# The order of the input projections around the first convolution, and TensorE products of constants at the start

## The chip, the cores and the metric

The kernel runs as one program on the 8 cores of one Trainium2 chip. Each core has its own part of the tokens and all weights, and no core waits for another. The metric is the device time of the slowest core in microseconds (us).

## The reference, cut to what matters

One layer of a decoder: a mixer with two groups of heads, then a squared-ReLU MLP, both added to the input, then a last RMSNorm.

```python
def mixer(h, conv_hist, pool_hist, pos0, w_in, ...):
    proj = jnp.einsum('btd,de->bte', h, w_in)          # 2048 -> 3 x 1024
    a, gate, xb = proj[..., :C], proj[..., C:2*C], proj[..., 2*C:]
    u = a * jax.nn.sigmoid(gate)
    c = depthwise_causal_conv(concat([conv_hist, u]), w_dw, b_dw)   # 31 taps
    c = jax.nn.silu(head_layernorm(c, ln_g, ln_b))      # heads of 128 channels
    p = multiscale_pool(pool_hist, xb, pos0, w_pool, pool_scale)    # windows 2, 4, 8, 16
    y = jnp.einsum('bte,ed->btd', concat([c, p]), w_out)
x = x + mixer(rmsnorm(x)); x = x + sq_relu_mlp(rmsnorm(x)); out = rmsnorm(x)
```

The convolution and the pooling also return their last inputs as new states.

## The kernel before

A core has 1118 token columns (30 of halo, 1024 of a prompt, 64 of samples), with the channels on the 128 partitions. The columns are cut in three blocks `tb`: 0 and 1 with 512 columns, 2 with the last 94. Everything is written out by hand: each engine has its own function, in which its instructions stand in program order with semaphore waits, and nothing is reordered.

The names. `("g", j)`, `("a", j)` and `("x", j)` are the projections of 128 channels for gate, value and pooling input; each needs one block of `w_in` (1 MB of floats, cast to 512 KB in the ring of 9 slots) and, per column block, 16 products on TensorE (`proj`, L493). Below they are called g3, a3, x6 and so on. `("cv", j)` is the convolution of 128 channels (`conv`, L562): 96 products with 32-row results, whose moving operands are the four arrays `R[0..3]`. `("ln", j)` is the head normalisation of that result (L569, L571), `("pm", i)` the product of the pooling (L586).

The start. SyncE loads `xs0` (block 0 of the input, 8 chunks), `xs2`, and after the weights of the fourth projection `xs1` (block 1). ScalarE and VectorE convert the chunks (L734, L953) and square and sum them (L747, L947). TensorE first does the five projections of `FIRST` (g0, g1, a0, a1, g2) for block 0: the first, L523, chunk by chunk as the input comes, the others from L493. Then it does block 2, then block 1 chunk by chunk for all five (L543). Sums over the channels for RMSNorm are products with ones (L500). VectorE reads a gate result with `gate` (L977), ScalarE applies the sigmoid (L752), GpSimd multiplies (L418) and VectorE multiplies with the value in `glu` (L987, L990) into `U`. From then on the table `MAIN` sets the order on all engines.

From `U` to the convolution. When u of channel block j is complete, SyncE copies it four times within SBUF into `R[0..3]` (`load_r`, L358, 400 KB each). There is one set of R, so these four copies for block j+1 also wait until convolution j is done. SyncE also loads the pooling history (`load_xhist`, L347), in the order of `MAIN`, and waits there until an earlier pooling has been finished (L1037). GpSimd issues all weight loads (`load_w`, L408) and the convolution history (`load_hist`, uch), each with its wait in program order; after the wait `eng.wait_ge(s_r, 64)`, for the first set of R, it issues a burst of them.

PSUM has 8 banks, given to the units in turn. `FREE` says for each unit which read of the bank's last user TensorE has to await; `RANK` counts the reads of VectorE and ScalarE in their order of issue.

Of the kernel before, what the change touches and what calls it, by code (L numbers as in the profile page):

```python
# [26 lines left out]
NR = 9  # L27
# [7 lines left out]
def bc(ap, dims):  # L35
# [7 lines left out]
PASSES = [(0, 320), (320, 288), (608, 256), (864, 224)]  # L43

FIRST = [("g", 0), ("g", 1), ("a", 0), ("a", 1), ("g", 2)]
MAIN = [("a", 2), ("x", 7), ("cv", 0), ("x", 6), ("ln", 0), ("g", 3), ("a", 3), ("cv", 1), ("pm", 3), ("g", 4), ("ln", 1),
# [3 lines left out]
SS_FIRST = {2: 0, 3: 2}  # L50
CHUNKS = FIRST + [it for it in MAIN if it[0] in "gax"]
ROW = {"a": 0, "g": CC, "x": 2 * CC}
GATE_ORDER = [(0, 0), (1, 0), (2, 0), (0, 2), (1, 2), (2, 2), (0, 1), (1, 1), (2, 1)] + [(j, tb) for j in range(3, 8) for tb in range(3)]
# [2 lines left out]
def build():  # L56
# [25 lines left out]
    with contextlib.ExitStack() as st:  # L82
# [92 lines left out]
        def bank(b, n=512):  # L175
            return psum[:, b, 0:n]
# [4 lines left out]
        held, count, cursor = {}, {"act": 0, "dve": 0}, [0]  # L181

        def rank(name, engine):
            count[engine] += 1
            RANK[name] = count[engine]
            return engine, count[engine]
# [207 lines left out]
        def gpsimd_program():  # L394
            eng = nc.gpsimd

            def load_w(b):
                if b < BLK_WO:
                    kind, j = CHUNKS[b]
                    src = win_d[b]  # L400
                elif b < BLK_UP:
                    src = wout_d[b - BLK_WO]
                else:
                    g, i = divmod(b - BLK_UP, 16)
                    src = wup_d[8 * g + i] if i < 8 else wdn_d[8 * g + i - 8]
                if AFTER[b] is not None:
                    eng.wait_ge(s_unit, AFTER[b])
                eng.dma_start(out=RING[SLOT[b]], in_=src).then_inc(s_w[SLOT[b]], 16)  # L408

            def load_hist(j):  # L410
                if j >= 3:
                    eng.wait_ge(s_r, 64 * (j - 2))
                eng.dma_start(out=U[j % 3][:, PC:PC + NSEQ * 34], in_=uch_d[j]).then_inc(s_hist[j % 3], 16)

            def sig_times_rs(j, tb):
                c0, n = TB[tb]
                eng.wait_ge(s_sig, GI[(j, tb)])
                eng.tensor_tensor(out=SIG[j % 2][:, c0:c0 + n], in0=SIG[j % 2][:, c0:c0 + n], in1=RSB[:, c0:c0 + n], op=ALU.mult  # L418
                                  ).then_inc(s_sgr, 1)

            load_w(0)
            eng.memset(onesf, 1.0).then_inc(s_const, 1)
            eng.memset(onesb, 1.0 / 128.0).then_inc(s_const, 1)
            eng.memset(EPSC, EPS).then_inc(s_const, 1)
            for s in range(3):
                eng.memset(U[s][:, PC + NSEQ * 34:UW], 0.0).then_inc(s_const, 1)
            eng.wait_ge(s_x0[4], 16)
            load_w(1)
            eng.wait_ge(s_x0[5], 16)
            load_w(2)  # L430
            eng.wait_ge(s_x0[7], 16)
            load_w(3)
            load_w(4)
            for j, tb in GATE_ORDER[:3]:
                sig_times_rs(j, tb)
            eng.wait_ge(s_x1[4], 16)
            load_hist(0)
            load_hist(1)
            load_w(5)
            eng.wait_ge(s_x1[6], 16)  # L440
            load_w(6)
            load_w(7)
            for j, tb in GATE_ORDER[3:6]:
                sig_times_rs(j, tb)
            load_w(8)
            load_hist(2)
            load_w(NR)
            load_w(NR + 1)
            for j, tb in GATE_ORDER[6:9]:
                sig_times_rs(j, tb)  # L450
            eng.wait_ge(s_r, 64)
            for n in range(2, 5):
                load_w(NR + n)
            eng.dma_start(out=WP, in_=wpool_d.rearrange("p (g k d) -> p g k d", g=4, k=2)).then_inc(s_wp, 16)
            n = 5
            for kind, j in MAIN:
                if kind == "g":
                    for tb in range(3):
                        sig_times_rs(j, tb)
                if kind in "gax":  # L460
                    load_w(NR + n)
                    n += 1
                if kind == "cv" and j + 3 < 8:
                    load_hist(j + 3)
            for b in range(NR + n, 168):
                load_w(b)

            for k, (c0, n) in enumerate(PASSES):
                for i in range(1, PAIRS[k]):
                    eng.wait_ge(s_sq, SQ7(k, i))  # L470
                    if SUM7(k, i) > 1:
                        eng.wait_ge(s_sum7, SUM7(k, i) - 1)
                    acc = ACC7[k % 2][:, :, 0:n]
                    eng.tensor_tensor(out=acc, in0=acc, in1=RR7[SLOT7[(k, i)]][:, :, 0:n], op=ALU.add).then_inc(s_sum7, 1)  # L474

        def tensor_program():
# [8 lines left out]
            def weights(b):  # L485
                eng.wait_ge(s_w[SLOT[b]], LOADS[b])
                return SLOT[b]
# [25 lines left out]

            eng.wait_ge(s_const, 6)

            slot = weights(0)
            b = begin((FIRST[0][0], FIRST[0][1], 0))
            for c in range(16):
                if c % 2 == 0:
                    eng.wait_ge(s_hta, c // 2 + 1)  # L520
                else:
                    eng.wait_ge(s_htd, c // 2 + 1)
                ins = eng.matmul(bank(b), W16[slot][:, c, :], HT[:, c, 0:512], start=(c == 0), stop=(c == 15))  # L523
            ins.then_inc(s_unit, 1)
            for n in range(1, 5):
                kind, j = FIRST[n]
                proj((kind, j, 0), weights(n), 0)
                if n in SS_FIRST:
                    sum_squares(0, SS_FIRST[n], ACCA, 15 if n == 2 else 19)
# [403 lines left out]
        def vector_program():  # L933
# [16 lines left out]
            def convert(tb, src, s_in, i):  # L950
                c = 2 * i + 1
                eng.wait_ge(s_in[i], 16)
                eng.tensor_scalar(out=HT[:, c, 512 * tb:512 * tb + 512], in0=src[:, c, :], scalar1=GV[:, 0, c:c + 1],  # L953
                                  scalar2=None, op0=ALU.mult).then_inc(s_htd, 1)
# [125 lines left out]
            prepare_last()  # L1080
            gate(0, 0)
            gate(1, 0)
            convert(1, XS1, s_x1, 0)
            glu(0, 0)
            glu(1, 0)
            gate(2, 0)
            for i in range(1, 8):
                convert(1, XS1, s_x1, i)
                if i == 2:
                    gate(0, 2)  # L1090
                    gate(1, 2)
                if i == 5:
                    glu(0, 2)
                    glu(1, 2)
                if i == 6:
                    gate(2, 2)
                add_squares(1, (1,) if i == 1 else (2 * i - 2, 2 * i - 1))
# [247 lines left out]
```

## Time and profile before

| | |
|---|---|
| median of 3 runs | 1307.41 us (1306.89 to 1307.77) |
| profiled execution | 1309.67 us |
| span of its slowest core, core 2 | 1308.6 us |
| spans of the 8 cores | 1302.7 to 1308.6 us |
| TensorE busy | 1265.9 us, 97% of the span |
| VectorE, ScalarE, GpSimd busy | 682.2, 412.0, 158.9 us |

The span runs from the first to the last instruction on a core. Times in the rows count from the span's start, and all rows are of core 2 where no other core is named. A row of the timeline gives start, duration, engine, line, operation and count of a run of instructions, and in brackets the idle time of the engine before it with what ended it. An engine name with a q is its queue of DMA issues.

### The profile page before, as it was taken

To read this page: it belongs to the slowest core of one execution; us is meant where nothing else is said; L and a number is where in the kernel's file an instruction comes from. 1 tells how busy PE (TensorE), PEld (TensorE's weight loads), DVE (VectorE), ACT (ScalarE), POOL (GpSimd) and SP (SyncE) were. 2 spreads that over 40 slices of the span, in tenths; PEclk is the share of its full clock that TensorE was granted. 3 is DMA by queue.
4 is the path that set the end of the run, shared out by engine and by line. 5 is a ranking of instruction groups with operands and counts; after the bars stand their busy time and mean duration, and the time that the engine had idled before them with its cause. 6 is when DMAs were issued, how large, how long until landed. Compare 5 with 4: busy or idle time off the path is not lost.

```text
span 1308.6 us, 26097 instructions; the slowest of 8 cores (1302.7 to 1308.6 us)
## 1 busy us (share of the span) xinstructions
PE 1265.9 (97%) x9544; PEld 767.9 (59%) x9544; DVE 682.2 (52%) x1085; ACT 412.0 (31%) x698; POOL 158.9 (12%) x236
## 2 busy tenths in 40 slices
PE   4989999999999999999999999999999999999996
PEld 1444545444444446854874684586477468548785
DVE  4647666644335576534644544553464455346356
ACT  4624564564332100410330140042024004103575
POOL 1222112000000000000000000000000000000263
PEclk9999999999999999999999999999999999999998
DMA  9978785687218434444443444444344444444525
GB/s 209 219 132 186 160 163 106 125 249 163 47 33 158 78 67 74 89 73 74 82 82 65 81 78 72 78 78 83 68 77 86 66 76 86 76 71 81 97 82 194
DMA packets 43786, 136.12 MB, mean 104 GB/s; under 512 B 4576, under 2 KB 14944, under 8 KB 43104
## 3 DMA queue, kind: packets, MB, share of 16 engines
q0 software_dynamic: 25488, 89.73, 39.8%
q1 hardware_dynamic: 18176, 44.73, 12.1%
q8 instruction: 81, 1.33, 0.4%
q14 instruction: 41, 0.34, 0.1%
HBM read 201.37 MB, written 12.11 MB: 163 GB/s over the span
## 4 chain that ended last, share of the span: by engine, by line
PE 91%; DMA 2%; issue 2%; DVE 2%; ACT 1%; SPq 1%; POOL 0%; DVEq 0%; ACTq 0%; POOLq 0%
PE psum L681 35%; PE psum L630 28%; PE psum L493 10%; PE psum L607 9%; PE psum L667 5%; PE psum L562 2%; PE psum L543 1%; DMA arena<-xs 1%; DMA arena<-w_in 1%; DMA arena<-arena 1%; PE psum L586 1%; DVE arena L1249 0%; DVE arena L1031 0%; DVE arena L1037 0%; ACT arena L919 0%
## 5 line engine op out<-in xcount | busy, mean ns | idle before, releaser
L681 PE MATMUL psum<-arena 128*128 128x512 bf16 (+5 forms) x3200 | 474.3, 311 | 1.9 <-ACT arena L728 1.2
L681 PEld LDWEIGHTS psum<-arena 128*128 128x128 bf16 x3200 | 251.8, 98 | 224.5 <-issue 3.5
L630 PE MATMUL psum<-arena 128*128 128x272 bf16 x3136 | 365.5, 279 | 0.8
L630 PEld LDWEIGHTS psum<-arena 128*128 128x128 bf16 x3136 | 305.9, 98 | 58.6 <-issue 2.7
L1139 DVE TENSOR_TENSOR arena<-psum,arena 128x512 f32<-128x512 f32 (+1 forms) x384 | 192.6, 532 | 268.6 <-PE psum L681 215.7
L493 PE MATMUL psum<-arena 128*128 128x512 bf16 (+1 forms) x1056 | 166.8, 318 | 3.5 <-DMA arena<-w_in 2.4
L876 ACT ACTIVATE arena<-psum 128x272 f32<-128x272 f32 x56 | 22.3, 398 | 417.1 <-PE psum L630 401.0
L493 PEld LDWEIGHTS psum<-arena 128*128 128x128 bf16 x1056 | 83.2, 98 | 86.7 <-issue 9.0
L607 PE MATMUL psum<-arena 128*128 128x512 bf16 (+1 forms) x768 | 118.1, 317 | 0.4 <-ACT arena L838 0.4
L885 ACT ACTIVATE arena<-psum 128x544 f32<-128x544 f32 x56 | 35.0, 625 | 201.1 <-DVE arena L1224 201.1
L607 PEld LDWEIGHTS psum<-arena 128*128 128x128 bf16 x768 | 57.6, 98 | 61.0 <-issue 0.5
L408 POOL DMA_DIRECT2D arena<-w_up x64 | 33.8, 529 | 422.8 <-PE psum L681 280.0
L408 POOL DMA_DIRECT2D arena<-w_down x64 | 33.7, 531 | 412.0 <-PE psum L630 250.5
L1224 DVE TENSOR_TENSOR arena<-arena,psum 128x544 f32<-128x544 f32 x56 | 40.4, 721 | 70.0 <-PE psum L630 70.0
L894 ACT ACTIVATE arena<-arena 128x1088 bf16<-128x1088 f32 x56 | 62.2, 1111 | 8.5 <-ACT arena L889 0.4
L667 PE MATMUL psum<-arena 128*128 128x512 bf16 (+1 forms) x384 | 59.5, 317 | 0.0
L947 DVE TENSOR_TENSOR arena<-arena 128x512 f32<-128x512 f32 (+1 forms) x75 | 44.9, 598 | 17.9 <-ACT arena L852 13.2
L1215 DVE TENSOR_TENSOR arena<-psum,arena 128x272 f32<-128x272 f32 x56 | 24.7, 442 | 53.4 <-PE psum L630 53.4
L860 ACT ACTIVATE arena<-arena 128x512 bf16<-128x512 f32 (+1 forms) x48 | 28.4, 591 | 65.6 <-DVE arena L1139 65.6
L1228 DVE TENSOR_TENSOR arena<-psum,arena 128x544 f32<-128x544 f32 x56 | 40.6, 725 | 15.2 <-PE psum L630 15.1
L667 PEld LDWEIGHTS psum<-arena 128*128 128x128 bf16 x384 | 28.9, 98 | 30.9 <-issue 1.1
L474 POOL TENSOR_TENSOR arena<-arena 128x640 f32<-128x640 f32 (+3 forms) x25 | 38.3, 1532 | 27.0 <-ACT arena L913 25.8
(83 smaller groups left out, 848.5 us busy)
## 6 DMA issues: line engine op xcount, KB each, us to landing
arena<-w_up POOLq DMA_DIRECT2D x64, 512.0 KB, 5.1
arena<-w_down POOLq DMA_DIRECT2D x64, 512.0 KB, 5.2
arena<-arena SPq DMA_DIRECT2D x32, 400.0 KB, 6.9
arena<-w_in POOLq DMA_DIRECT2D x24, 512.0 KB, 9.7
arena<-xr SPq DMA_DIRECT2D x4, 2176.0 KB, 12.2
arena<-xs SPq DMA_DIRECT2D x16, 512.0 KB, 11.6
arena<-w_out POOLq DMA_DIRECT2D x16, 512.0 KB, 6.5
y<-arena SPq DMA_DIRECT2D x4, 640.0 KB, 3.2
```

What stands on the lines that cost most here:

```text
L408: eng.dma_start(out=RING[SLOT[b]], in_=src).then_inc(s_w[SLOT[b]], 16)
L474: eng.tensor_tensor(out=acc, in0=acc, in1=RR7[SLOT7[(k, i)]][:, :, 0:n], op=ALU.add).then_inc(s_sum7, 1)
L493: ins = eng.matmul(bank(b, n), W16[slot][:, c, :], HT[:, c, c0:c0 + n], start=(c == 0), stop=(c == 15))
L607: ins = eng.matmul(bank(b, n), W16[slot][:, c, :], HC[:, c, c0:c0 + n], start=(first and c == chunks[0]), stop=(last and c == chunks[-1]))
L630: ins = eng.matmul(bank(b, SUB), lhs[:, c, :], rhs[:, c, :], start=(first and c == 0), stop=(c == 7), skip_group_check=not first)
L667: ins = eng.matmul(bank(b, n), W16[slot][:, c, :], H2T[:, c, c0:c0 + n], start=(c == 0), stop=(c == 15))
L681: ins = eng.matmul(bank(b, n), lhs, ATP[f // 2][:, f % 2, c0:c0 + n], start=(f == 0), stop=(f == 7))
L894: eng.activation(out=out, in_=z.rearrange("p (c h) t -> p c h t", c=2), func=AF.Square).then_inc(s_at, 1)
L947: eng.tensor_tensor(out=dst, in0=dst, in1=src, op=ALU.add).then_inc(s_acc, 1)
L1139: eng.tensor_tensor(out=X1[d][:, c0:c0 + n], in0=bank(b, n), in1=X1[d][:, c0:c0 + n], op=ALU.add).then_inc(s_read["dve"], 1)
L1224: eng.tensor_tensor(out=ef, in0=ef, in1=psum[:, bp:bp + 2, 0:SUB], op=ALU.subtract).then_inc(s_read["dve"], 1)
L1228: eng.tensor_tensor(out=z[:, 0:4:3, :], in0=psum[:, br:br + 2, 0:SUB], in1=ef, op=ALU.add).then_inc(s_read["dve"], 1)
```

## The change

It has five parts.

1. In `MAIN`, x6 moves ahead of cv0, and g3 ahead of ln0.
2. TensorE gets products of a constant tile with itself into bank 7 (`warm`): 28 before the first projection, one after each even chunk and four after each odd one within it (none after the last chunk), and 8 after it.
3. VectorE's two reads of the block-2 gates of g0 and g1, `gate(0, 2)` and `gate(1, 2)`, move from among the conversions of block 1 to right behind `gate(1, 0)`, ahead of the first of these conversions.
4. The table `FIRST_READS` gives those reads their new ranks.
5. GpSimd issues the weight loads of ring blocks 9 and 10 (a3 and g4) behind the wait for the first R, not ahead of it.

```diff
-MAIN = [("a", 2), ("x", 7), ("cv", 0), ("x", 6), ("ln", 0), ("g", 3), ("a", 3), ("cv", 1), ("pm", 3), ("g", 4), ("ln", 1),
+MAIN = [("a", 2), ("x", 7), ("x", 6), ("cv", 0), ("g", 3), ("ln", 0), ("a", 3), ("cv", 1), ("pm", 3), ("g", 4), ("ln", 1),
...
+            if name in FIRST_READS:
+                RANK[name] = FIRST_READS.index(name) + 1
+                count[engine] = len(FIRST_READS)
+                return engine, RANK[name]
...
             load_hist(2)
-            load_w(NR)
-            load_w(NR + 1)
             for j, tb in GATE_ORDER[6:9]:
                 sig_times_rs(j, tb)
             eng.wait_ge(s_r, 64)
-            for n in range(2, 5):
+            for n in range(5):
                 load_w(NR + n)
...
+            def warm(n):
+                for _ in range(n):
+                    eng.matmul(bank(7), onesb, bc(onesb, [[0, 4], [1, 128]]), start=True, stop=True)
+
+            warm(28)
             slot = weights(0)
...
                 ins = eng.matmul(bank(b), W16[slot][:, c, :], HT[:, c, 0:512], start=(c == 0), stop=(c == 15))
+                if c < 15:
+                    warm(4 if c % 2 else 1)
             ins.then_inc(s_unit, 1)
+            warm(8)
...
             gate(0, 0)
             gate(1, 0)
+            gate(0, 2)
+            gate(1, 2)
             convert(1, XS1, s_x1, 0)
...
-                if i == 2:
-                    gate(0, 2)
-                    gate(1, 2)
```

The lines of the changed file stand a few to twelve further down, so the rows of before and after are shown apart. First TensorE from the second projection of `MAIN` (x7) to the normalisation of channel block 0. Before: x7, cv0 (32-row results), x6, ln0.

```order
L493 MATMUL psum<-arena 128x512 x32
L493 MATMUL psum<-arena 128x94 x16
L562 MATMUL psum<-arena 32x512 x64
L562 MATMUL psum<-arena 32x64 x32
L493 MATMUL psum<-arena 128x512 x32
L493 MATMUL psum<-arena 128x94 x16
L569 MATMUL psum<-arena 128x512
```

Now: x7, x6, cv0, g3, ln0.

```order
L497 MATMUL psum<-arena 128x512 x32
L497 MATMUL psum<-arena 128x94 x16
L497 MATMUL psum<-arena 128x512 x32
L497 MATMUL psum<-arena 128x94 x16
L574 MATMUL psum<-arena 32x512 x64
L574 MATMUL psum<-arena 32x64 x32
L497 MATMUL psum<-arena 128x512 x32
L497 MATMUL psum<-arena 128x94 x16
L581 MATMUL psum<-arena 128x512
```

Between u0 and cv0 there are now three projections and not two; between cv0 and cv1 there are two (g3, a3) and not three (x6, g3, a3).

Second GpSimd, from the last loads ahead of the sigmoid products of block 1 to the next products. Before:

```order
L413 DMA arena<-uch 128x544
L408 DMA arena<-w_in 128x2048 [waits unit_done] x2
L418 TENSOR_TENSOR arena<-arena 128x512 [waits sigmoid] x3
L408 DMA arena<-w_in 128x2048 [waits r_in,unit_done]
L408 DMA arena<-w_in 128x2048 [waits unit_done] x2
L454 DMA arena<-w_pool 128x2048
L408 DMA arena<-w_in 128x2048 [waits unit_done] x2
L413 DMA arena<-uch 128x544 [waits r_in]
L408 DMA arena<-w_in 128x2048 [waits unit_done]
```

Now:

```order
L419 DMA arena<-uch 128x544
L424 TENSOR_TENSOR arena<-arena 128x512 [waits sigmoid] x3
L414 DMA arena<-w_in 128x2048 [waits r_in,unit_done]
L414 DMA arena<-w_in 128x2048 [waits unit_done] x4
L458 DMA arena<-w_pool 128x2048
L414 DMA arena<-w_in 128x2048 [waits unit_done] x3
L419 DMA arena<-uch 128x544 [waits r_in]
```

The two loads ahead of the products are gone, and the burst behind the wait for R (r_in) has eight weight loads and w_pool, and then the history, where it had five, w_pool and the history.

Third SyncE, whose copies from arena to arena are those of R. Before:

```order
L358 DMA arena<-arena 128x1x1600 [waits dve_read_bank,u_done]
L358 DMA arena<-arena 128x1x1600 x3
L358 DMA arena<-arena 128x1x1600 [waits dve_read_bank,u_done,unit_done]
L358 DMA arena<-arena 128x1x1600 x3
L347 DMA arena<-xph 128x304 [waits pool_done]
```

Now:

```order
L364 DMA arena<-arena 128x1x1600 [waits dve_read_bank,u_done]
L364 DMA arena<-arena 128x1x1600 x3
L353 DMA arena<-xph 128x304 [waits pool_done]
L364 DMA arena<-arena 128x1x1600 [waits dve_read_bank,u_done,unit_done]
L364 DMA arena<-arena 128x1x1600 x3
```

The load of the pooling history, with its wait for the finished pooling of x7, has moved ahead of the second set of R.

## Rows read from the trace of the kernel before

**Rows 1.** The page, busy time and share of each engine.

```profile
PE 1265.9 (97%) x9544; PEld 767.9 (59%) x9544; DVE 682.2 (52%) x1085; ACT 412.0 (31%) x698; POOL 158.9 (12%) x236
```

**Rows 2.** Span and mean granted TensorE clock of core 0.

```profile
core 0: 1305.8 us, clock 0.996
```

**Rows 3.** Timeline of TensorE, core 2, 12 to 123 us.

```profile
12.80 1.94 PE L523 MATMUL psum<-arena 128*128 128x512 bf16 x4 [12.80 <-DMA arena<-w_in]
...
23.68 1.01 PE L523 MATMUL psum<-arena 128*128 128x512 bf16 x2 [0.80 <-ACT arena L734]
27.13 9.58 PE L493 MATMUL psum<-arena 128*128 128x512 bf16 x32 [2.44 <-DMA arena<-w_in]
...
41.04 6.97 PE L493 MATMUL psum<-arena 128*128 128x512 bf16 x96
...
51.78 18.47 PE L543 MATMUL psum<-arena 128*128 128x512 bf16 x77 [3.12 <-DVE arena L977]
70.09 1.02 PE L500 MATMUL psum<-arena 128*128 128x512 f32 x2
70.95 15.32 PE L493 MATMUL psum<-arena 128*128 128x512 bf16 x96
89.79 5.66 PE L562 MATMUL psum<-arena 128*32 128x512 bf16 x96 [3.52 <-DMA arena<-arena]
95.38 7.75 PE L493 MATMUL psum<-arena 128*128 128x512 bf16 x48
...
119.13 3.98 PE L562 MATMUL psum<-arena 128*32 128x512 bf16 x96
```

**Rows 4.** The chain that ended last, 36 to 42 us: start, us, what.

```profile
37.56 3.45 PE psum L493 x16
```

**Rows 5.** Timeline of VectorE, core 2.

```profile
39.17 1.29 DVE L977 TENSOR_TENSOR arena<-psum,arena 128x512 f32<-128x512 f32 x2 [0.17 <-ACT arena L730]
...
52.87 1.02 DVE L947 TENSOR_TENSOR arena<-arena 128x512 f32<-128x512 f32 x1 [0.48 <-ACT arena L747]
...
63.27 3.07 DVE L947 TENSOR_TENSOR arena<-arena 128x512 f32<-128x512 f32 x4
...
105.21 1.54 DVE L1037 SCALAR_TENSOR_TENSOR arena<-arena 128x1328 bf16<-128x1328 f32 x1
```

**Rows 6.** Granted clock in two windows; the last three numbers are PEclk, DMA share, GB/s.

```profile
52.00:54.00 2.00, 2.00 (x8) 0.83 (x8) 1.52 (x3) 2.00 (x6) 1.99 (x4) 0.68 1.08 185
90.00:92.00 2.00, 2.00 (x28) 0.95 (x24) 0.38 (x1) 0.00 (x0) 1.75 (x4) 0.56 0.00 0
```

**Rows 7.** DMA issues at 20.2, 98 and 93.5 us: KB each, us to landing.

```profile
arena<-w_in POOLq DMA_DIRECT2D x1, 512.0 KB, 11.8
...
arena<-arena SPq DMA_DIRECT2D x1, 400.0 KB, 19.0
...
arena<-uch POOLq DMA_DIRECT2D x1, 136.0 KB, 24.3
```

**Rows 8.** Timeline of SyncE's queue, 94 to 99 us.

```profile
95.55 2.72 SPq L358 DMA_DIRECT2D arena<-arena  x4
```

**Rows 9.** DMA queues, 81 to 85 us, then 102 to 106 us: packets, MB, share.

```profile
q1 hardware_dynamic: 203, 0.59, 89.8%
...
q0 software_dynamic: 154, 0.57, 72.5%
q1 hardware_dynamic: 158, 0.45, 31.4%
```

**Rows 10.** Core 0: TensorE's first two convolutions; SyncE's queue and landing, 94 us.

```profile
88.33 3.99 PE L562 MATMUL psum<-arena 128*32 128x512 bf16 x96 [2.29 <-DMA arena<-arena]
...
116.00 3.98 PE L562 MATMUL psum<-arena 128*32 128x512 bf16 x96
...
93.82 1.34 SPq L358 DMA_DIRECT2D arena<-arena  x2
...
arena<-arena SPq DMA_DIRECT2D x1, 400.0 KB, 18.6
```

More of the change, by code:

```diff
@@ L50 @@
 SS_FIRST = {2: 0, 3: 2}
+FIRST_READS = [("g", 0, 0), ("g", 1, 0), ("g", 0, 2), ("g", 1, 2), ("a", 0, 0), ("a", 1, 0), ("g", 2, 0), ("a", 0, 2), ("a", 1, 2),
+               ("g", 2, 2)]
 CHUNKS = FIRST + [it for it in MAIN if it[0] in "gax"]
```

## The prediction

> **What bounds the kernel now.** I read the page, then the spans of the cores, then TensorE's timeline for the part that the change touches, then the DMA views for what its waits wait for. TensorE is busy 97% of the span [rows 1], so the time is its work plus its pauses. Behind the second convolution the change leaves the order and the work as they are; I take the 1308.6 us of core 2 as the start of that part plus a fixed rest, and ask by how much the second convolution (cv1) starts earlier. The reader is to see five things in the timeline [rows 3]. The first projection waits for weights until 12.80 and then creeps with the input chunks to 24.7. The second waits until 27.13 for its weights. Block 1 stands still for 3.12 us until VectorE's gate reads (L977). The first convolution (cv0) stands 3.52 us for R. cv1, at 119.13, waits for nothing.
>
> After two of these pauses the clock is low: it is granted at 0.68 on average in 52 to 54 us and 0.56 in 90 to 92 us [rows 6], that is, partly its 1.2 GHz level in place of 2.4. Prices: at full clock 16 products of 512 columns take 3.45 us [rows 4], 0.216 each. The 32 of 27.13 took 9.58 and not 6.9, the 77 to 80 of block 1 took 18.47 and not 17.3, and cv0 took 5.66 where cv1 took 3.98 [rows 3]: 1.7 lost.
>
> **Part 1, start to the end of block 1.** The 28 constant products run while TensorE has nothing else, from about 3 us, as GpSimd's memsets allow; the 12.80 us of idle time cover them (28 x 0.216 to 0.43 = 6 to 12 us) [rows 3]. Within the first projection, 7 products per pair of chunks take 1.5 us at full clock; the pairs come at 12.8 to 23.7, seven steps of 1.56. They fit if the clock is high, and the projection ends near 24.5 as before. The 8 behind it (1.7 us) end before 27.13. So the gain is that g1 starts warm at the same time: its products end at 30.6. But the weights of a0 are issued at 20.2 and land 11.8 later, at 32.0 [rows 7], so the 2.7 us of warmth is cut to about 1: a0 ends at 35.5, the sum of squares at 36.4 where before the next product followed at 37.56 [rows 4]. Little of this 1 arrives: VectorE reads its first gate at 39.17 [rows 5], behind work on the last input block that does not move.
>
> The moved gate reads remove the 3.12 us pause; they need the block-2 products of g0 and g1, a few us ahead of block 1. The price is that VectorE stands before the first conversion of block 1, which before sat in an idle stretch and now comes at about 45.5; TensorE wants it only at the second chunk, 49. So block 1 starts at 48.0 (41.04 + 6.97), without a pause, and 80 x 0.216 = 17.3 ends it at 65.3. The sums of squares bind then: VectorE's last addition ends at 63.27 + 3.07 = 66.3 [rows 5]. The 0.48 us wait at 52.87 [rows 5] is one behind the sigmoids that waited for the moved reads; with the two short reads gone as well I take 0.6 off, 65.7. The final sum over channels, before at 70.09 [rows 3], starts at 65.7: **4.3 us gained**. Bounds: 3.5 if the gate reads hold VectorE 0.8 longer, 5 if the earlier start of 1 arrives whole. Late next in this stretch are the additions on VectorE.
>
> **Part 2, x7's end to cv1's start.** One projection takes 15.32 / 2 = 7.66 [rows 3]. Before, R was 3.52 us late for cv0; x6 in front covers it, with 4.1 to spare, so the pause and the cold 1.7 us go. The two weight loads taken from ahead of R can only bring R sooner, which now is worth nothing.
>
> But cv1 needs the second R, which cannot be copied before cv0 has ended. Core 2: cv0 ended at 89.79 + 5.66 = 95.45, the four copies were issued from 95.55 in 2.72 us [rows 8], so the last one at 97.6, and it landed 19.0 later [rows 7]: 116.6, **21.1 us after cv0's end**. cv1 started 23.7 after it: 2.5 us of slack behind three projections. Now x6 is gone from this stretch; g3, the normalisation (0.9) and a3 take 2 x 7.66 + 0.9 = 16.2. Unless the copies get quicker, TensorE waits 21.1 + 0.2 - 16.2 = **5.1 us** there, and nothing behind cv1 on TensorE can go past it: pm3, g4 and the rest are queued in program order.
>
> Will they be quicker? They took that long because the weight burst runs beside them: alone the R queue moved 0.59 MB in 4 us, beside weights 0.45 MB while the weights moved 0.57 [rows 9]; and the first bytes came late. The change makes this heavier: three more weight loads in the burst (a3, g4, and the one behind x6), 1.5 MB more, at 0.57 MB per 4 us some 11 us more. The burst's head start over R grows from about 5 to about 9 us, which takes off less than that. So the contention covers the whole copy again. SyncE also issues the history load (152 KB) ahead of R now, 0 to 1.4 us at 0.45 MB per 4 us; I take 0.7. Its wait is for the pooling of x7 (L1037), which in x6's steps was done at 106.75 [rows 5], 3.6 after x6; that is just ahead of cv0's end and costs nothing.
>
> The Trainium skill ("DMA: Bandwidth & Descriptors", Queues, rings and completion order) says that each DMA engine takes the queue rows that have work in turn, packet by packet. The trace agrees roughly, 0.45 to 0.57. By even turns the four copies would cross in 12.9 us and not in 14.6 and the wait would be 3.4.
>
> From x7's end to cv1's start, core 2. Before: 3.52 + 5.66 + 23.7 = 32.9. Now: 7.66 + 3.98 + 21.1 + 0.2 + 0.7 = 33.6. That is 0.8 later. And after a pause of 5 us cv1 starts cold, as cv0 did after 3.52: 1.7 more. Part 2: **2.5 us lost**. Net on core 2: 4.3 - 2.5 = 1.8 gained, 1306.8.
>
> Other cores had less to win. Core 0: cv0 waited 2.29 and was warm (3.99); its last copy, issued at 94.5, landed 18.6 later, 113.1, 20.8 after cv0's end [rows 10]. Before: 2.29 + 3.99 + 23.7 = 30.0; now 7.66 + 3.98 + 20.8 + 0.9 = 33.3, plus 1.7 cold: 5.0 lost, 4.3 gained, 1305.8 [rows 2] to 1306.5. So the slowest core ends near 1306.8, whichever it is.
>
> Other stretches. The three added loads delay the uch history behind the burst (it took 24.3 us [rows 7]) by some 11 us: VectorE then stands in a3's last step for about 9 us. TensorE meets that only at the second normalisation's banks, some 7 us after my landing; I put it at nothing. a3's own weights are first in the burst, due 18 us after it begins.
>
> **Sum.** 1308.6 - 1.8 = 1306.8 of span. The profiled execution took 1309.67, and 1.8 less is 1307.9; the median of the runs, 1307.41, is 2.26 below the profiled time, so I carry the difference over: 1307.41 - 1.8, rounded to **1305.7**.
>
> **The rivals.**
> A (forecast, 0.60): cv1's new wait eats most of the gain. 1303 to 1308.5 is this case's own range: part 1 between 3.5 and 5, the wait between 3.4 and 6.5, cv1 warm or cold.
> B (0.22): the copies land within the 16.2 us. For it: the burst starts earlier relative to them, and the copies of the first set, mostly alone, needed about 12 us. Against: more than 20 us on two cores. Then 3.52 + 1.7 + 4.3 = 9.5 go: 1297.9. It decides when the copy is 5 us quicker; halfway is 1302.
> C (0.10), slower: the constant products hurt. If they ran at the low clock throughout, 7 per pair are 3.0 us against 1.56 between pairs; the first projection would end at 12.8 + 8 x 3.0 = 36.8, 10 us after g1's weights, so about 10 lost less the 4.3: 1313. It decides from 2.1 us per pair up. Against: g1 and a0, after the creeping first projection, became warm within their own 9.58 us [rows 3], and 28 products now run ahead of everything.
> D (0.08): the changes at the start bring nothing (the gate reads hold VectorE as long as they release TensorE) and the wait at cv1 comes all the same: 1307.41 + 2.5, 1309.9.
>
> **How the numbers follow.** A change of under 0.2%, 2.6 us, can't be told from none. Faster (below 1304.8): all of B but 0.02, and 0.19 of A: 0.39. Slower (above 1310.0): C and a little of D and A: 0.12. The same: 0.49. Range 1299.0 to 1309.0: outside are half of B, C and part of D.
>
> **What would show it.** No pause in block 1 and its sum of squares near 65.7 right; g1 warm at 27.1, a0 waiting 1.4 us for its weights; no wait at cv0; a wait of about 5 us at cv1 for arena<-arena with a low clock behind it. What would make it wrong: copies of the second R that land within 16 us of cv0's end; a first projection that ends well after 24.7; a new wait behind cv1.

## The result and the profile after

| | before | changed |
|---|---|---|
| median, measured beside each other | 1307.77 us | 1313.6 us (7 executions) |
| ratio to before, 95% interval | | 1.0039 (1.0026 to 1.0052) |
| profiled execution | 1309.67 us | 1316.32 us |
| span of its slowest core | 1308.6 us (core 2) | 1315.3 us (core 7) |
| spans of the 8 cores | 1302.7 to 1308.6 us | 1307.7 to 1315.3 us |

The changed kernel is slower by 0.39%, about 5.1 us, where 0.1% faster was forecast; the time lies above the forecast's range. Disturbed executions are left out of every ratio here; of the kernel e1_order they left only two (1312.87 and 1314.8 us), so it has none and was run again as e12_order_again.

The busy times are those of [rows 1] but for the constant products. From the page and the view of the cores:

```profile
PE 1279.2 (97%) x9616; PEld 775.0 (59%) x9616; DVE 681.2 (52%) x1085; ACT 411.9 (31%) x698; POOL 159.0 (12%) x236
...
core 2: 1307.9 us, clock 0.993
...
core 7: 1315.3 us, clock 0.990
```

TensorE's timeline on core 7, the counterpart of [rows 3]; the columns are the same.

```profile
2.92 7.93 PE L522 MATMUL psum<-arena 128*128 128x512 bf16 x28 [2.92 <-POOL arena L432]
...
24.16 1.89 PE L522 MATMUL psum<-arena 128*128 128x512 bf16 x8
27.16 3.61 PE L497 MATMUL psum<-arena 128*128 128x512 bf16 x16 [1.10 <-DMA arena<-w_in]
34.65 6.53 PE L497 MATMUL psum<-arena 128*128 128x512 bf16 x16 [3.88 <-DMA arena<-w_in]
...
53.38 17.43 PE L555 MATMUL psum<-arena 128*128 128x512 bf16 x80
71.21 1.10 PE L504 MATMUL psum<-arena 128*128 128x512 f32 x2 [0.40 <-DVE arena L959]
72.15 22.89 PE L497 MATMUL psum<-arena 128*128 128x512 bf16 x144
94.97 3.98 PE L574 MATMUL psum<-arena 128*32 128x512 bf16 x96
98.89 7.75 PE L497 MATMUL psum<-arena 128*128 128x512 bf16 x48
...
107.39 7.74 PE L497 MATMUL psum<-arena 128*128 128x512 bf16 x48
123.50 6.82 PE L574 MATMUL psum<-arena 128*32 128x512 bf16 x96 [8.37 <-DMA arena<-arena]
```

Four things are to be seen. The constant products fit into the pauses: 28 from 2.92 to 10.85, the last 8 until 26.05, and g1 (27.16) runs warm, 16 products in 3.61 us. The next projection, a0, waits 3.88 us for its weights and is then cold: 6.53 us. The pause ahead of block 1 (53.38) is gone, and so is the one ahead of cv0 (94.97). At cv1 there is a new wait, not of 5.1 but of 8.37 us, and cv1 takes 6.82 us behind it where it took 3.98.

Core 2, the core of [rows 3], has the same picture with earlier weights: a0 at 29.08, the final sum at 63.09, 7.0 us ahead of the 70.09 of before, cv0, and cv1 behind an even longer wait (8.77).

```profile
29.08 3.61 PE L497 MATMUL psum<-arena 128*128 128x512 bf16 x16 [0.56 <-DMA arena<-w_in]
...
63.09 1.10 PE L504 MATMUL psum<-arena 128*128 128x512 f32 x2 [0.50 <-DVE arena L959]
...
86.85 3.99 PE L574 MATMUL psum<-arena 128*32 128x512 bf16 x96
...
115.79 6.89 PE L574 MATMUL psum<-arena 128*32 128x512 bf16 x96 [8.77 <-DMA arena<-arena]
```

The granted clock in three windows of core 7, within the new wait, in cv1, and in a0, with columns as in [rows 6]: 0.50 of full speed, the 1.2 GHz level, after each idle stretch and on into the products behind it.

```profile
120.00:122.00 2.00, 0.00 (x0) 0.00 (x0) 0.00 (x0) 0.00 (x0) 0.00 (x0) 0.50 1.08 260
124.00:126.00 2.00, 2.00 (x24) 0.80 (x20) 0.00 (x0) 0.00 (x0) 0.32 (x1) 0.50 1.08 210
35.00:37.00 2.00, 2.00 (x6) 0.76 (x5) 1.38 (x1) 1.40 (x1) 0.00 (x0) 0.50 0.92 154
```

What cv1 waits for, on SyncE's queue of core 7, against [rows 8], and then the landings, against [rows 7]: the first and the last copy of R, the history load, and a0's weights (issued at 19.88).

```profile
98.74 0.33 SPq L353 DMA_DIRECT2D arena<-xph  x1
99.27 2.78 SPq L364 DMA_DIRECT2D arena<-arena  x4
```

```profile
arena<-arena SPq DMA_DIRECT2D x1, 400.0 KB, 13.4
...
arena<-arena SPq DMA_DIRECT2D x1, 400.0 KB, 21.8
...
arena<-xph SPq DMA_DIRECT2D x1, 152.0 KB, 10.2
...
arena<-w_in POOLq DMA_DIRECT2D x1, 512.0 KB, 14.6
```

Each of SyncE's transfers is late: the small history load takes 10.2 us, the first copy behind it 13.4. The DMA queues of core 7 show why. For 104 to 108 us, then 108 to 112, with q0 the weights and q1 SyncE's transfers: packets, MB, share.

```profile
q0 software_dynamic: 139, 0.51, 78.6%
q1 hardware_dynamic: 139, 0.19, 19.7%
...
q0 software_dynamic: 159, 0.58, 74.4%
q1 hardware_dynamic: 156, 0.44, 30.2%
```

The two queues get the same number of packets in each stretch, 139 and 139, then 159 and 156, as in [rows 9] (154 and 158). What differs is the MB: in 104 to 108 us, when the history is crossing, SyncE's 139 packets carry 0.19 MB. So the history's 128 rows of 1.2 KB take nearly as long as the 128 rows of a 400 KB copy: at 139 packets in 4 us, 128 take 3.7 us. The five transfers, the history and the four copies, make 720 packets on this queue together, 144 each (a packet for each of the 128 rows and 16 of 4 bytes); at the 160 to 165 in 4 us of the later stretches that is 3.5 to 3.6 us a transfer.

**The split of the time.** The table gives means over the 8 cores of each profiled execution, worked out from TensorE's timelines: a, start of the final sum over channels of block 1 (before at 70.09 on core 2); b, from there to cv0's end; c, cv0's end to cv1's start; d, cv1; then b + c + d; then the ratio of times. From cv1's end to the end of the span all kernels take 1185.3 to 1186.1 us on the mean, before 1185.7 and changed 1185.5, but for e4 (1188.1) and e10 (1186.7). So a and b + c + d hold the whole difference.

| kernel | a | b | c | d | b+c+d | ratio (95%) |
|---|---|---|---|---|---|---|
| before | 68.4 | 23.4 | 23.7 | 4.0 | 51.1 | 1 |
| changed | 66.8 | 27.7 | 24.4 | 6.6 | 58.7 | 1.0039 (1.0026 to 1.0052) |
| e12, order only | 67.9 | 27.7 | 23.1 | 5.5 | 56.3 | 1.0029 (1.0019 to 1.0040) |
| e5, gate reads only | 64.3 | 22.1 | 23.7 | 4.0 | 49.8 | 0.9964 (0.9951 to 0.9977) |
| e6, constants only | 67.1 | 23.7 | 23.7 | 4.0 | 51.4 | 1.0002 (0.9992 to 1.0012) |
| e2, both | 65.4 | 22.9 | 23.7 | 4.0 | 50.6 | 0.9967 (0.9956 to 0.9978) |
| e9, e2 and 8 more constants | 64.0 | 22.0 | 23.7 | 4.0 | 49.7 | 0.9961 (0.9945 to 0.9977) |
| e3, changed, loads back | 65.0 | 27.7 | 22.7 | 6.2 | 56.6 | 1.0022 (1.0012 to 1.0032) |
| e8, changed, history behind R | 64.5 | 27.7 | 20.9 | 5.9 | 54.5 | 1.0002 (0.9992 to 1.0012) |
| e11, e8 and 32 KB ahead of R | 65.1 | 27.7 | 23.8 | 6.0 | 57.6 | 1.0017 (1.0006 to 1.0028) |
| e7, changed, wait filled | 64.2 | 27.7 | 24.3 | 4.0 | 56.0 | 1.0011 (1.0001 to 1.0021) |
| e4, changed, loads paced | 65.0 | 27.7 | 16.1 | 4.0 | 47.8 | 0.9976 (0.9966 to 0.9986) |
| e10, best version | 64.9 | 27.7 | 16.1 | 4.0 | 47.8 | 0.9950 (0.9931 to 0.9970) |

Column a varies by a microsecond or two between executions of one start, with the landing of single weights (in the changed kernel from 63.1 on core 2 to 71.2 on core 7), so its judge is the ratio. Columns b and c vary little once x6 stands ahead of cv0; d, where cv1 is cold, lies between 5.2 and 6.9 from core to core.

### The profile page after: what moved, and what is told of

Same layout as the page of the kernel before. It is cut to its first block, busy times and chain, and to the rows that moved or that the text cites. A ratio compares the mean times of both kernels' runs of the same rounds, so it can differ in the third digit from the quotient of the medians.

```text
span 1315.3 us, 26241 instructions; the slowest of 8 cores (1307.7 to 1315.3 us)
## 1 busy us (share of the span) xinstructions
PE 1279.2 (97%) x9616; PEld 775.0 (59%) x9616; DVE 681.2 (52%) x1085; ACT 411.9 (31%) x698; POOL 159.0 (12%) x236
## 4 chain that ended last, share of the span: by engine, by line
PE 89%; DMA 4%; DVE 2%; issue 2%; ACT 1%; SPq 0%; DVEq 0%; ACTq 0%; POOLq 0%
PE psum L693 35%; PE psum L642 28%; PE psum L497 10%; PE psum L619 9%; PE psum L679 4%; PE psum L574 2%; DMA arena<-arena 2%; DMA arena<-xs 1%; DMA arena<-w_in 1%; PE psum L598 1%; DVE arena L1043 1%; DVE arena L1049 0%; DVE arena L1260 0%; DVE arena L959 0%; ACT arena L931 0%
## 5 line engine op out<-in xcount | busy, mean ns | idle before, releaser
L619 PEld LDWEIGHTS psum<-arena 128*128 128x128 bf16 x768 | 57.6, 98 | 61.0 <-issue 0.5
L574 PE MATMUL psum<-arena 128*32 128x512 bf16 (+1 forms) x768 | 34.7, 340 | 8.4 <-DMA arena<-arena 8.4
```

The source lines that it names most:

```text
L574: ins = eng.matmul(dst, WT[j % 2][:, q, k, :], rhs, start=(k == 0), stop=(k == 7))
L619: ins = eng.matmul(bank(b, n), W16[slot][:, c, :], HC[:, c, c0:c0 + n], start=(first and c == chunks[0]), stop=(last and c == chunks[-1]))
```

## The experiments

The theory after the result: the start brings what was forecast, and the loss is in the second R, made late by the history load ahead of it and by the heavier burst, with cv1 cold behind a long wait. The rivals: the start brings less (the constants hurt, or the gate reads only move a pause); the bytes and not the packets ahead of R count; or something behind cv1 became slower.

**e1_order and e12_order_again: the new order alone.**

```diff
-MAIN = [("a", 2), ("x", 7), ("cv", 0), ("x", 6), ("ln", 0), ("g", 3), ("a", 3),
+MAIN = [("a", 2), ("x", 7), ("x", 6), ("cv", 0), ("g", 3), ("ln", 0), ("a", 3),
```

> The kernel before with the new table MAIN alone (x6 ahead of the first convolution, g3 ahead of the first normalisation); start, gate reads and weight loads as before. Theory 1 (the second set of R crosses beside the weight burst and has lost one projection of cover): no wait at the first convolution, 21 to 23 us from the end of the first convolution to the landing, a wait of 5 to 7 us at the second and a cold second convolution (6.5 to 6.9 in place of 3.98), so about 4 to 6 us slower than before, 1312. Rival (the loss of the changed kernel comes from its start, and the order is neutral): within 2 us of before.

> The kernel before with the new table MAIN alone, once more, since its first runs left too few to compare. R lands 22.5 to 23.5 us after the first convolution's end, wait of 6 to 8 us at the second; 4 to 6 us slower than before.

The order alone is slower: 1.0029, 3.8 us, just short of the 4 to 6 expected. The last copy lands 22.8 us after cv0's end (mean of the cores). The cold cv1 of e1 takes 5.7 us, not the 6.5 to 6.9 expected. TensorE on core 7 of e12:

```profile
49.98 18.47 PE L543 MATMUL psum<-arena 128*128 128x512 bf16 x77 [3.12 <-DVE arena L977]
...
119.28 5.68 PE L562 MATMUL psum<-arena 128*32 128x512 bf16 x96 [7.15 <-DMA arena<-arena]
```

The gate pause is there as before, and there is a wait of about 7 us at cv1, with the loads of a3 and g4 still outside the burst. So most of the loss comes with the order. It includes the history load ahead of R, which follows from `MAIN` on SyncE.

**e5_gates, e6_warm and e2_start: the parts of the start.** e5 is the kernel before with `gate(0, 2)` and `gate(1, 2)` ahead of `convert(1, XS1, s_x1, 0)` and their ranks, e6 the kernel before with the `warm` calls, e2 has both.

```diff
e5, e2:
             gate(1, 0)
+            gate(0, 2)
+            gate(1, 2)
             convert(1, XS1, s_x1, 0)
e6, e2:
+            warm(28)
...
+                if c < 15:
+                    warm(4 if c % 2 else 1)
...
+            warm(8)
```

> The changed kernel with the old table MAIN and the two weight loads in their old place: the constant products and the moved gate reads alone. Theory 1: block 1 ends 1 to 3 us earlier on most cores, with cores on which the third projection waits for weights so long that it runs cold and ends later; first convolution waits for R as before; total 0 to 3 us faster than before. Rival (start is the cause): 3 us or more slower than before.

> The kernel before with the moved gate reads (and their ranks) alone. The constant products and the gate reads together took 4.3 us off. Theory 1 (the pause inside block 1 is what the start is worth, and the products of constants add little, since the third projection waits for its weights anyway): the 3.1 us pause of block 1 is gone, 2.5 to 4 us faster than before. Rival (warmth carries it): less than 1.5 us faster.

> The kernel before with the constant products alone. Theory 1: the second projection is warm, the third then waits 1.5 to 4 us for its weights and is cold on the cores where that is longest; within 1.5 us of before, the 3.1 us pause in block 1 still there. Rival (warmth carries the start's gain): 2.5 us or more faster.

The gate reads alone give 0.9964, 4.7 us, all of the gain and more than the 2.5 to 4 expected; the constants alone 1.0002, nothing that can be told; both 0.9967. TensorE on core 0 of e5: block 1 without a pause, the final sum, and cv0. In e5 cv0 is warm on all 8 cores, behind waits of 1.7 to 2.1 us; before it was cold on cores 2, 4 and 5 (5.7, 5.7 and 6.9 us).

```profile
47.98 17.43 PE L553 MATMUL psum<-arena 128*128 128x512 bf16 x80
65.82 1.10 PE L506 MATMUL psum<-arena 128*128 128x512 f32 x2 [0.41 <-DVE arena L957]
...
84.15 3.99 PE L572 MATMUL psum<-arena 128*32 128x512 bf16 x96 [2.08 <-DMA arena<-arena]
```

In e6 the pause ahead of block 1 stands as in [rows 3]. On cores 6 and 7 input chunks came late (TensorE waits for ScalarE within the first projection, 2.26 us on core 6, 1.03 and 1.19 on core 7), and g1 starts straight behind the constants at 28.3, where it started at 24.8 to 27.1 before. g1 and a0 are warm on all cores, and on the mean of the cores block 1 starts 1.0 us sooner than before (49.3 against 50.3), which does not show in the ratio. Core 6:

```profile
28.30 7.07 PE L495 MATMUL psum<-arena 128*128 128x512 bf16 x32
...
50.45 18.47 PE L553 MATMUL psum<-arena 128*128 128x512 bf16 x77 [3.12 <-DVE arena L987]
```

**e9_fill_a0: constants ahead of a0 too.**

```diff
                 kind, j = FIRST[n]
+                if n == 2:
+                    warm(8)
                 proj((kind, j, 0), weights(n), 0)
```

> The constant products and the moved gate reads alone (old order, old loads), with 8 further products of constants (1.7 us) between the second projection and the wait for the third one's weights. Theory 1 (where the third projection's weights are late, its cold products and what stands behind them make that core the slowest one): no core with a cold third projection, slowest core 1 to 3 us earlier than in the profile without the fill (1306.9). Rival (weights' landing alone sets it): as without the fill, 1303 to 1305.

In e2 the slowest core, core 6, had the picture of the changed kernel's core 7; the second row is e9's core 0 at the same place:

```profile
33.87 5.17 PE L499 MATMUL psum<-arena 128*128 128x512 bf16 x16 [3.88 <-DMA arena<-w_in]
```

```profile
31.23 3.61 PE L499 MATMUL psum<-arena 128*128 128x512 bf16 x16 [0.20 <-DMA arena<-w_in]
```

The fill keeps a0 warm. In the profiled executions the slowest core of e9 spans 1300.7 us, that of e2 1306.9, but the ratios, 0.9961 and 0.9967, can't be told apart: in the other executions of e2 no core was above 1303.6. The median of e9, 1304.1 us, is what the rival said.

**e3_loads_back: the changed kernel with the loads of a3 and g4 ahead of the wait for R again.**

```diff
             load_hist(2)
+            load_w(NR)
+            load_w(NR + 1)
...
-            for n in range(5):
+            for n in range(2, 5):
```

> The changed kernel with the two weight loads (a3, g4) issued where they were, ahead of the wait for R. Theory 1 (every weight copy that is still queued beside R lengthens its crossing): the burst is two loads shorter, R lands 21 to 22.5 us after the first convolution's end and not 24, wait at the second convolution 5 to 6.5 us and not 8.4: 2 to 3 us faster than the changed kernel. Rival (the length of the burst does not matter, only that there is one during the whole copy): same wait of 8 to 9 us, same time as the changed kernel.

1.0022 against 1.0039, 2.2 us less, as expected, though the two intervals overlap. The last copy lands 22.4 us after cv0's end (mean of the cores), not 24.2, and c and d are shorter by 1.7 and 0.4. Core 0's wait is still large:

```profile
119.74 6.82 PE L576 MATMUL psum<-arena 128*32 128x512 bf16 x96 [6.92 <-DMA arena<-arena]
```

**e8_xph_behind: the changed kernel with the history load behind the second R.**

```diff
                 if kind == "cv" and j < 7:
                     load_r(j + 1)
-                if kind == "x" and 7 - j + 1 >= 2 and j > 0:
+                if kind == "cv" and j == 0:
+                    load_xhist(2)
+                if kind == "x" and 7 - j + 1 >= 3 and j > 0:
                     load_xhist(7 - j + 1)
```

> The changed kernel with the pooling history's load issued behind the second set of R, as before, and not ahead of it. If the history in front of R's copies lengthens their crossing: R lands 1 to 2 us sooner after the first convolution's end, wait 6.5 to 7.5 us and not 8.4, 1 to 2 us faster than the changed kernel. If it is the longer weight burst alone: R lands 24 us after as in the changed kernel and the time is within 1 us of it.

1.0002: the largest part of the loss is gone with this one load. The last copy lands 20.7 us after cv0's end, 3.5 earlier than in the changed kernel, where 1 to 2 had been expected. All of it is won by the first copy (10.1 us after cv0's end against 13.6); the others follow in steps of about 3.5 us in both. SyncE's queue and TensorE on core 3:

```profile
95.33 2.75 SPq L364 DMA_DIRECT2D arena<-arena  x4
```

```profile
116.18 6.52 PE L576 MATMUL psum<-arena 128*32 128x512 bf16 x96 [4.77 <-DMA arena<-arena]
```

The wait is 4.73 on the mean, close to the 5.1 of the forecast. SyncE's issue is not what cost the time: in the changed kernel the copies were issued 0.5 us behind the history and 0.3 us after cv0's end, here 0.1 us after it.

**e11_small: bytes or packets?** e8 with a load of 128 rows of 256 B, 32 KB, to a place that nothing reads, ahead of the second R.

```diff
+                if kind == "cv" and j == 0:
+                    eng.wait_ge(s_pool, 1)
+                    eng.dma_start(out=JUNK, in_=xph_d[0][:, 0:64]).then_inc(s_junk, 16)
                 if kind == "cv" and j < 7:
                     load_r(j + 1)
```

> The changed kernel with the pooling history's load behind the second set of R, but with another load of as many packets (128 partitions) and few bytes (256 B each, 32 KB in all) in its place ahead of R; it goes to a place that is not in use. If R is delayed by turns (each packet of its queue takes its turn beside a weight packet, whatever its size): R lands 2.5 to 3.5 us later than with nothing ahead (20.7), at 23 to 24 us after the first convolution's end. If by bytes: at 0.45 MB per 4 us these 32 KB are 0.3 us, R lands at 21.

The last copy lands 23.5 us after cv0's end, 2.8 later than in e8; 152 KB had cost 3.5. By bytes it would be 0.3 (32 KB at 0.45 MB in 4 us). Core 3, SyncE's queue, TensorE, and the DMA queues in 97.8 to 101.8 us:

```profile
94.09 0.33 SPq L374 DMA_DIRECT2D arena<-xph  x1
94.62 2.62 SPq L366 DMA_DIRECT2D arena<-arena  x4
```

```profile
117.97 6.00 PE L581 MATMUL psum<-arena 128*32 128x512 bf16 x96 [7.49 <-DMA arena<-arena]
```

```profile
q0 software_dynamic: 166, 0.59, 91.8%
q1 hardware_dynamic: 125, 0.03, 6.8%
```

125 packets of SyncE's took this stretch and carried 0.03 MB, while the weights moved at their usual 0.59. So it is not the bytes. No run changes the number of rows, so a fixed price for each load ahead of R is not excluded by the time; that it is the packets rests on these counts.

**e7_fill_cv1: the changed kernel with 36 constant products ahead of cv1's wait for R.**

```diff
                 eng.wait_ge(s_wt, j + 1)
+                if j == 1:
+                    b = begin(("cv", 1, 0))
+                    for _ in range(36):
+                        eng.matmul(bank(b), onesb, bc(onesb, [[0, 4], [1, 128]]), start=True, stop=True)
                 eng.wait_ge(s_r, 64 * (j + 1))
```

> The changed kernel with 36 further products of constants (7.8 us at full clock) in the pause ahead of the second convolution, into the bank that this convolution is about to fill. Theory 1 (of the pause's price 2.9 us are the cold products behind it): the second convolution takes 3.98 and not 6.8 us, the wait for R ends at the same time, 2 to 3 us faster than the changed kernel. Rival (the cold clock behind the pause costs nothing at the end): same time as the changed kernel.

1.0011 against 1.0039. R is as late as in the changed kernel (c 24.3), but cv1 is warm. Core 2:

```profile
110.34 7.93 PE L565 MATMUL psum<-arena 128*128 128x512 bf16 x36
118.52 3.98 PE L578 MATMUL psum<-arena 128*32 128x512 bf16 x96 [0.24 <-DMA arena<-arena]
```

The low clock cost 2.6 us on the mean (d 6.6 against 4.0).

**e4_paced and e10_best: the weights beside the copies.** In e4, the changed kernel, GpSimd issues behind the first R only two weight loads, the history of the convolution and w_pool; the others follow in twos and threes, each group behind a later set of R. e10 also has e8's place for the history, some weight loads of the late burst earlier, and no constants.

```diff
-            for n in range(5):
-                load_w(NR + n)
+            plan = {None: [9, 'hist', 10, 'wp'], ('a', 3): (2, [11, 12]), ('a', 4): (3, [13, 14, 15]), ('x', 4): (4, [16, 17]), ('a', 5): (5, [18, 19]), ('a', 6): (6, [20, 21, 22])}
...
+                if (kind, j) in plan:
+                    wait, blocks = plan[(kind, j)]
+                    eng.wait_ge(s_r, 64 * wait)
+                    for b in blocks:
+                        load_w(b)
```

> The changed kernel with GpSimd's weight loads paced: behind the first R only a3, the convolution history, g4 and w_pool; then two or three loads each time a further set of R has landed. Theory 1: the second R lands 12 to 15 us after the first convolution's end, no wait at the second convolution (3.98, warm), 8.4 + 2.9 us of the changed kernel come back: 1302 to 1304. Rival (R is slow by itself, or SyncE's issue binds): the wait stays above 5 us and the time near 1312.

> The moved gate reads, x6 ahead of the first convolution, the pooling history behind the second R, weight loads paced by the sets of R; no products of constants. Theory 1: no wait at the first nor at the second convolution; 1 to 2 us faster than the moved gate reads alone, 1302. Rival (behind the second convolution the paced order loses what it won, on the pooling products): 1304 or more.

In e4 the last copy lands 12.0 to 13.7 us after cv0's end and cv1 waits for nothing, though the history is still ahead of R. Core 0, TensorE at cv1 and far behind it, then VectorE:

```profile
111.50 3.98 PE L581 MATMUL psum<-arena 128*32 128x512 bf16 x96
...
264.29 3.38 PE L605 MATMUL psum<-arena 128*128 128x512 bf16 x11 [3.57 <-DVE arena L1056]
```

```profile
253.93 0.20 DVE L1032 COPY arena<-arena 128x64 f32<-128x64 f32 x1 [4.69 <-DMA arena<-xph]
```

It gets 0.9976, 3.1 us below before and short of what was expected. Behind cv1 it is 2.4 us longer than before on the mean: VectorE waits for a late pooling history, which took 20.7 us to land on core 0. In e10 that load takes 11.6 us and the stretch behind cv1 is 1.4 us shorter than in e4. e10 gets 0.9950 (three executions), faster than before and than the changed kernel (1.0039). Its interval overlaps that of the gate reads alone (0.9964), so these runs don't tell whether it beats them.

## Why the prediction was wrong

**What held.** The pauses went and came where they were named: the pause of block 1 gone, g1 warm at 27.1, a wait for a0's weights, no wait at cv0, a wait at cv1 for R with a low clock behind it, the late uch history without effect (1185.5 us behind cv1 against 1185.7). The start's gain was sized 4.3; the start alone (e2) gives 0.33%, 4.3, and the gate reads alone 4.7. That the two 4.3 agree is partly luck: the forecast's 4.3 is for the final sum of block 1, column a, which comes 3.0 earlier on the mean where the start is changed (65.1 over e2, e3, e4, e7, e8, e11 and the changed kernel, against 68.1 over before, e1 and e12), and in e2 cv0's lower wait and the narrower spread of the cores add the rest. The constants, at most 1 us in the forecast, give none. "a0 waits 1.4" was the place with most spread: 0.56 on core 2, 3.88 on core 7, whose final sum came at 71.21 and not 65.7.

**What failed: the sizes of part 2.** It was to lose 2.5 us on core 2. It lost 6.6: 53.0 us from the final sum to cv1's end before (70.09 to 119.13 + 3.98), 59.6 after (63.09 to 122.68), and 7.6 on the mean of the cores. On core 0 it was to lose 5.0 and lost 8.9. The terms, with core 2's measured value:

| term, us | forecast | core 2 | column of the split |
|---|---|---|---|
| x6 in front of cv0, less the wait | +4.1 | +4.1 | b |
| cv0 warm | -1.7 | -1.7 | b |
| cv0's end to cv1's start | -1.7 (23.7 to 22.0) | +1.3 (23.7 to 24.95) | c |
| cv1 cold | +1.7 | +2.9 | d |

1. **The history load ahead of R**: "0 to 1.4 us at 0.45 MB per 4 us; I take 0.7". It cost 3.5 (e8), outside its bounds. The bound was made from the MB of [rows 9]; the packets in the same row were the price: 158 in 4 us, so 128 take 3.2. e11 shows the same with 32 KB. The Trainium skill ("DMA: Bandwidth & Descriptors", Queues, rings and completion order) says that an engine serves the queues that have work in turn, packet by packet. The trace agrees, 139 packets against 139. The prediction held this rule against MB, 0.45 to 0.57, called that roughly even, and took 12.9 us for the four copies from even MB; by packets the same row was even already (154 and 158), so the rule left no speed-up to hope for. And it did not ask what the rule makes of the load set ahead of the copies.
2. **The added weight loads**: "contention covers the whole copy again", at no cost. Taking two of the three back brings the landing 1.8 us forward (e3, 24.2 to 22.4). With the history behind R all three together make a net 0.5 (e8, 20.7, against 20.2 before). The copy had not been fully beside weights: from one landing to the next it took less than 3.5 us on some cores, 2.1 on core 4 before and 2.0 on core 2 of e3. How much of it runs free depends on when it ends.
3. **The cold cv1**: 1.7, taken from core 2's cv0 behind a wait of 3.52. It was 2.9 on core 2 and 2.6 on the mean. The kernel before already had both prices: on its core 5 cv0 took 6.90, 2.9 more than when warm, behind a wait of 3.84. The price does not follow the length of the wait either, as core 5 of e12 shows, with 5.27 behind 8.04:

```profile
87.21 6.90 PE L562 MATMUL psum<-arena 128*32 128x512 bf16 x96 [3.84 <-DMA arena<-arena]
```

```profile
120.69 5.27 PE L562 MATMUL psum<-arena 128*32 128x512 bf16 x96 [8.04 <-DMA arena<-arena]
```

Over all profiles cold convolutions took 5.2 to 6.9 us, so a single core's row was too little to price the term with. What decides within this span is open.

On core 2 the start of cv1 was missed by 3.0 us (24.95 for 22.0) and the clock by 1.2, together the 4.1 between 2.5 and 6.6. The last step of the prediction's sum also slipped by 0.1, which changes nothing: 1307.41 - 1.8 is 1305.6.

**The rivals.** A's mechanism happened, past its upper bound. B (copies within 16.2 us) did not come by itself; e4 and e10 made it come, at 11.0 to 13.7 us. C was wrong in the time: e6 is at 1.0002, though on two of its cores g1 starts only at 28.3, straight behind the constants; how much of that is theirs and how much the late input's is open. D was wrong too: the start brings its gain. D's sign, slower, came with the mechanism of A.

**What stays open.** By the time of the slowest core the parts do not add: the order gives +3.8 us, the start -4.3, but both together (e3) +2.9. By the mean of the 8 cores, over the executions that the ratios use, they nearly do: +5.2 (e12), -3.3 (e2), +2.7 (e3), and the changed kernel is at 1309.3 against 1304.2 to 1304.4 before, +5.0. The rest is the spread: the slowest core is 3.0 to 3.4 us above the mean before, 1.8 in e12, 2.3 in e2, 3.2 in e3 and 3.0 in the changed kernel. Why it is smaller in e12 and e2 was not followed up; which core has late weights changes from one execution to the next. The split of item 2 between lateness and number of the loads is not settled, nor why 32 KB cost 2.8 us and 152 KB 3.5.

## What to carry to other kernels

Price a transfer that moves ahead of an awaited one by its packets beside the other queue's traffic, not by its bytes: here 128 rows cost 2.8 to 3.5 us whether they carried 32, 152 or 400 KB (other numbers of rows were not tried). Price a cold stretch from all cores, not from one. When a unit moves ahead of the event that triggers a copy, it leaves the cover of the copy: add its time to the wait before counting the stall that it fills. And where a burst of loads and an awaited copy share the engines, try issuing the loads in groups behind the copies first: here it took the copy from 24 to 13 us behind its trigger (e4) and the wait with it.

## What the runs showed of the hardware

- A load of 152 KB in 128 rows delayed the copies behind it by 3.5 us, one of 32 KB in 128 rows by 2.8, where copies of 400 KB follow each other 3.5 us apart beside weights (core 7 of the changed kernel: the first lands at 99.3 + 13.4 = 112.7, the fourth 0.2 us ahead of cv1's start, at 123.3, three steps of 3.5). The equal counts of the two queues do not show how many packets an engine takes in one turn. With the weights nearly out of the way, on core 0 of e4 from 97 to 101 us, SyncE's queue moved 330 packets beside 103:

```profile
q1 hardware_dynamic: 330, 0.71, 57.3%
q0 software_dynamic: 103, 0.36, 44.4%
```

- The 72 constant products around and within the first projection warmed g1 and gave a ratio of 1.0002. In the profile of e6 a0 waited 1.4 us at most and ran warm too. In the changed kernel it waited up to 3.88 us, and then the clock was at 0.50 and a0 took 6.53 us. Where constants fill such a wait, the work behind it is warm: 3.61 us for a0 in e9, 3.98 for cv1 in e7.
- A cold convolution of 96 products took between 5.2 and 6.9 us, where a warm one took 3.98, and the length of the wait ahead of it did not order them (6.90 behind 3.84 us, 5.27 behind 8.04). At waits near 2 us it could be either: 3.99 on core 0 before (2.29), 5.67 on core 6 of e2 (1.99), where the granted clock was still 1.00 during the wait, 0.62 in 88 to 89 us, within the convolution that began at 87.32, and 0.50 behind that.
